# Gated units' input projection as three products of rounded parts

## The edit

The gated units' projection (`half = 0`) is computed as three products of rounded parts. ScalarE copies tokens (`g_up`) and weights (`gw_up`) to rounded high parts. VectorE subtracts them from the originals and writes the rounded low parts over the originals: `g_down` lies on `hT`, `gw_down` on `ws`. The queries, keys, values and branch gates still read plain `hT`, so GpSimd adds high and low part of the tokens back into `hT` after the last step of the gated units. ScalarE waits for all 24 of these additions before it writes queries and keys, which lie where the high parts were. The taps are dealt out anew between the gated units. The expression of a low part is the one that the merge stage uses. Left out of the diff below are offsets added to later semaphore counts and a renamed semaphore.

```diff
@@ -151,6 +151,10 @@
         w_down_first = rounded_at("w_down_first", K, 16, P)
         h_up = [rounded_at(f"h_up{q}", GLU + 1024 * q, 2, 512) for q in range(KD // 2)]
         h_down = [rounded_at(f"h_down{q}", HT + 2 * T * q, 2, T) for q in range(KD // 2)]
+        g_up = [rounded_at(f"g_up{c}", K + T * c, 1, T) for c in range(KD)]
+        g_down = [h_down[c // 2][:, c % 2, :] for c in range(KD)]
+        gw_up = [rounded_at(f"gw_up{i}", Q + 2048 * i, KD, 256) for i in range(2)]
+        gw_down = [rounded_at(f"gw_down{i}", R + 2048 * i, KD, 256) for i in range(2)]
         wo = plain_at("wo_raw", HT, KD, T)[:, :, 0:D]
         wo_conv = rounded_at("wo_conv", CONV, KC, CONV_W)[:, :, 0:D]
         wo_attn = rounded_at("wo_attn", Q, KC, T)[:, :, 0:D]
...
@@ -560,6 +564,12 @@
             nc.gpsimd.memset(eps_zero[0:1, :], 0.0).then_inc(rpb_zero, 1)
             nc.gpsimd.memset(wr, 0.0)
             nc.gpsimd.memset(glu, 0.0).then_inc(pads, 1)
+
+            for tc, (t0, n) in enumerate(TOK):
+                pool.wait_ge(u_ready, 18 + 2 * tc + 2)
+                for c in range(KD):
+                    nc.gpsimd.tensor_tensor(hT[:, c, t0:t0 + n], g_up[c][:, 0, t0:t0 + n].bitcast(F32),
+                                            g_down[c][:, t0:t0 + n].bitcast(F32), ALU.add).then_inc(pool_sum, 1)
             pool.wait_ge(conv_done, 1)
             def bias_rows(hp, h):
...
@@ -712,19 +722,29 @@
             for half in range(2):
-                if half:
-                    pe.wait_ge(u_free, 15)
                 for i in range(0, 2):
                     for jj in range(2):
+                        j = 2 * i + jj
                         pe.wait_ge(ws_in[jj], i * 32 + (64 + 64 * half))
                         for tc, (t0, n) in enumerate(TOK):
+                            if half and j == 0:
+                                pe.wait_ge(u_free, 12 + tc + 1)
                             pe.wait_ge(qk_free if half else u_free, i * 6 + (3 * jj + tc + 1))
                             for h in range(2):
+                                out, cols = bank[2 * tc + h][:, 0:n], slice(P * h, P * h + P)
                                 for k in range(KD):
-                                    if half == i == jj == h == 0:
-                                        pe.wait_ge(h_dve if k % 2 else h_act, 4 * tc + k // 2 + 1)
-                                    last = mm(bank[2 * tc + h][:, 0:n], ws[jj][:, k, P * h:P * h + P], hT[:, k, t0:t0 + n],
-                                              k == 0, k == KD - 1)
+                                    if half:
+                                        if j == h == 0:
+                                            pe.wait_ge(pool_sum, 8 * tc + k + 1)
+                                        last = mm(out, ws[jj][:, k, cols], hT[:, k, t0:t0 + n], k == 0, k == KD - 1)
+                                    else:
+                                        if tc == h == 0 and k % 4 == 0:
+                                            pe.wait_ge(wl_ok, 2 * j + k // 4 + 1)
+                                        if j == h == 0:
+                                            pe.wait_ge(hl_ok, 8 * tc + k + 1)
+                                        mm(out, gw_up[jj][:, k, cols], g_up[k][:, 0, t0:t0 + n], k == 0, False)
+                                        mm(out, gw_up[jj][:, k, cols], g_down[k][:, t0:t0 + n], False, False)
+                                        last = mm(out, gw_down[jj][:, k, cols], g_up[k][:, 0, t0:t0 + n], False, k == KD - 1)
                                 last.then_inc(u_ready, 1)
                             if tc:
                                 ada_turn(5 + tc, i * 4 + (8 * half + 2 * jj + tc + 8))
...
@@ -1216,14 +1236,44 @@
                         A_(dst[:, c, t0:t0 + n], bank[4 + g % 4][:, 0:n], ACT.Identity, bias=Bc[:, c, cnd:cnd + 1],
                            scale=Ac[:, c, cnd:cnd + 1]).then_inc(done, 1)
             act.wait_ge(t1_act, 12)
-            for g, (c, tc) in enumerate(tile_groups()):
-                if g % 2 == 0:
-                    t0, n = TOK[tc]
-                    cnd = 1 if tc == 2 else 0
-                    if tc == 0:
-                        act.wait_ge(mod1_ok, c // 4 + 1)
-                    A_(hT[:, c, t0:t0 + n], hT[:, c, t0:t0 + n], ACT.Identity, bias=sh1[:, c, cnd:cnd + 1],
-                       scale=A1[:, c, cnd:cnd + 1]).then_inc(h_act, 1)
+            def affine(tc, c):
+
+                t0, n = TOK[tc]
+                cnd = 1 if tc == 2 else 0
+                if tc == 0:
+                    act.wait_ge(mod1_ok, c // 4 + 1)
+                A_(hT[:, c, t0:t0 + n], hT[:, c, t0:t0 + n], ACT.Identity, bias=sh1[:, c, cnd:cnd + 1],
+                   scale=A1[:, c, cnd:cnd + 1]).then_inc(h_act, 1)
+
+            def g_hi(tc, cs_):
+
+                t0, n = TOK[tc]
+                for c in cs_:
+                    act.wait_ge(h_dve if c % 2 else h_act, 4 * tc + c // 2 + 1)
+                    A_(g_up[c][:, 0, t0:t0 + n], hT[:, c, t0:t0 + n], ACT.Copy).then_inc(hh_ok, 1)
+
+            def gw_hi(j, half):
+
+                act.wait_ge(ws_in[j % 2], 64 + 32 * (j // 2))
+                ks = slice(4 * half, 4 * half + 4)
+                A_(gw_up[j % 2][:, ks, :], ws[j % 2][:, ks, :], ACT.Copy).then_inc(wh_ok, 1)
+
+            act.wait_ge(t1_ready, 24)
+            affine(0, 0)
+            affine(0, 2)
+            g_hi(0, range(0, 4))
+            gw_hi(0, 0)
+            affine(0, 4)
+            affine(0, 6)
+            g_hi(0, (4, 5))
+            gw_hi(0, 1)
+            g_hi(0, (6, 7))
+            for tc in (1, 2):
+                for c in range(0, KD, 2):
+                    affine(tc, c)
+                g_hi(tc, range(KD))
+            gw_hi(1, 0)
+            gw_hi(1, 1)
             for i in range(0, 2):
@@ -1234,6 +1284,10 @@
                         act.wait_ge(u_free, i * 6 + (m + 2))
                         A_(sg[:, m % 2, 0:n], bank[2 * tc + 1][:, 0:n], ACT.Sigmoid).then_inc(sg_ok, 1)
                         ada_steps(tc, i * 4 + (2 * jj + 8), i * 8 + (16 + 4 * jj))
+                        if tc == 0 and 1 <= 2 * i + jj <= 2:
+                            for part in range(2):
+                                gw_hi(2 * i + jj + 1, part)
+            act.wait_ge(pool_sum, 24)
             for i in range(0, 2):
                 for jj in range(2):
                     for tc, (t0, n) in enumerate(TOK):
@@ -1648,8 +1702,29 @@
             link(V_.scalar_tensor_tensor(out=A1[:, 4:8, :], in0=sc1[:, 4:8, :], scalar=1.0, in1=bcast(CV["n1"] + 4, 4), op0=ALU.add, op1=ALU.mult))
             V_.memset(marks[:, 11:12], 0.0).then_inc(mod1_ok, 1)
             affine(0, (5, 7))
-            affine(1, (1, 3, 5, 7))
-            affine(2, (1, 3, 5, 7))
+
+            def g_lo(tc, cs_):
+
+                t0, n = TOK[tc]
+                for c in cs_:
+                    dve.wait_ge(hh_ok, 8 * tc + c + 1)
+                    V_.tensor_tensor(g_down[c][:, t0:t0 + n], hT[:, c, t0:t0 + n], g_up[c][:, 0, t0:t0 + n].bitcast(F32),
+                                     ALU.subtract).then_inc(hl_ok, 1)
+
+            def gw_lo(j, half):
+
+                dve.wait_ge(wh_ok, 2 * j + half + 1)
+                ks = slice(4 * half, 4 * half + 4)
+                V_.tensor_tensor(gw_down[j % 2][:, ks, :], ws[j % 2][:, ks, :], gw_up[j % 2][:, ks, :].bitcast(F32),
+                                 ALU.subtract).then_inc(wl_ok, 1)
+            g_lo(0, range(0, 4))
+            gw_lo(0, 0)
+            g_lo(0, (4, 5))
+            gw_lo(0, 1)
+            g_lo(0, (6, 7))
+            for tc in (1, 2):
+                affine(tc, (1, 3, 5, 7))
+                g_lo(tc, range(KD))
             def leave(dst, tc_, Ac, Bc, ready, done):
@@ -1685,27 +1760,33 @@
                     steps[0] += 1
             for tc in range(3):
                 gated_unit(0, tc)
-            taps(0, 0, 10)
+                if tc < 2:
+                    gw_lo(1, tc)
+            taps(0, 0, 6)
             gated_unit(1, 0)
-            taps(0, 10, 18)
+            taps(0, 6, 14)
             gated_unit(1, 1)
-            taps(0, 18, 24)
+            gw_lo(2, 0)
+            gw_lo(2, 1)
+            taps(0, 14, 17)
             gated_unit(1, 2)
-            taps(0, 24, TAPS)
-            taps(1, 0, 1)
+            taps(0, 17, 26)
             gated_unit(2, 0)
-            taps(1, 1, 9)
+            taps(0, 26, TAPS)
+            taps(1, 0, 3)
             gated_unit(2, 1)
-            taps(1, 9, 14)
+            gw_lo(3, 0)
+            gw_lo(3, 1)
+            taps(1, 3, 6)
             gated_unit(2, 2)
-            taps(1, 14, 24)
+            taps(1, 6, 15)
             gated_unit(3, 0)
-            taps(1, 24, TAPS)
-            taps(2, 0, 1)
+            taps(1, 15, 23)
             gated_unit(3, 1)
-            taps(2, 1, 6)
+            taps(1, 23, 27)
             gated_unit(3, 2)
-            taps(2, 6, TAPS)
+            taps(1, 27, TAPS)
```

(23 more changed lines are left out.)

## The program it belongs to

```python
h = rms_norm(x, norm1_g) * (1 + scale1) + shift1        # 1280 tokens x 1024
u = h @ w_in                                            # conv input | q, k, v | branch gates
val, gate = split(u[..., :1024])                        # 512 + 512 columns
v = val * sigmoid(gate)                                 # the gated units
v = depthwise_conv(v, width=31, centred) + conv_dw_b
v = silu(layer_norm(v, conv_ln_g, conv_ln_b)) @ w_conv_pw
# ... attention, merge, output projection, then 16 expert-choice SwiGLU experts
```

## Where the time went without the edit

| | value |
|---|---|
| time, median of 3 runs | 2777.97 us (2774.75 to 2778.36) |
| profiled execution | 2777.72 us, span 2775.9 us |
| TensorE busy | 2656.1 us (96%) |
| VectorE busy | 1725.9 us (62%) |
| ScalarE busy | 1284.0 us (46%) |
| GpSimd (POOL) busy | 192.4 us (7%) |
| chain that ended last | PE 90%, DVE 5%, ACT 2% |
| stretch 140 to 210 us | PE 68.98 us busy, DVE 67.37, ACT 5.08, clock 1.00 |
| stretch 210 to 280 us | PE 70.00 us busy, DVE 68.50, ACT 6.63, clock 1.00 |
| stretch 280 to 350 us | PE 70.00 us busy, DVE 14.51, ACT 7.36, clock 1.00 |
| one tap of the convolution (VectorE) | 1583 ns |
| one rounding copy of 128x512 / 128x1024 (ScalarE) | 618 / 1047 ns |

### Profiler output for the unedited kernel

One profiled execution on the slowest core, in us unless ns is written; L12 is line 12 of the kernel. 1 busy time (PEld: TensorE's weight loads), 2 busy tenths in 40 slices (PEclk: granted clock), 3 DMA queues, 4 the chain that ended last, 5 costly groups with the idle time before them and its releaser, 6 DMA issues.

```text
span 2775.9 us, 49590 instructions
## 1 busy us (share of the span) xinstructions
PE 2656.1 (96%) x21723; PEld 2024.0 (73%) x21723; DVE 1725.9 (62%) x2079; ACT 1284.0 (46%) x1867; POOL 192.4 (7%) x180
## 2 busy tenths in 40 slices
PE   6999999999999999869999999999999999999994
PEld 3555577666777897647887788778777877787783
DVE  4699234766434354556676677767667676776664
ACT  4000034555323232255565556656565555555554
POOL 0000011110000000000110011001101110110000
PEclk9999999999999999979999999999999999999997
DMA  8322222000333372277898889789879888898884
GB/s 260 91 90 78 61 56 50 15 1 25 91 100 98 99 202 110 107 243 268 283 298 258 283 291 287 268 281 293 281 265 298 276 282 274 288 296 259 283 276 169
DMA packets 457504, 543.75 MB, mean 196 GB/s; under 512 B 26304, under 2 KB 409387, under 8 KB 457290
## 3 DMA queue, kind: packets, MB, share of 16 engines
q1 hardware_dynamic: 449610, 519.60, 57.2%
q0 software_dynamic: 7680, 20.98, 3.4%
HBM read 513.27 MB, written 27.28 MB: 195 GB/s over the span
## 4 chain that ended last, share of the span: by engine, by line
PE 90%; DVE 5%; ACT 2%; DMA 1%; issue 1%; SPq 0%; POOL 0%; DVEq 0%; POOLq 0%; ACTq 0%
PE bank L658 85%; PE bank L661 4%; DVE arena L1683 2%; DVE arena L1756 1%; DVE arena L1766 1%; ACT arena L1287 1%; DVE arena L2102 0%; DMA arena<-in_x_sample 0%; ACT arena L1291 0%; DMA arena<-xhat,arena 0%; DMA arena<-in_w_attn_o 0%; DMA arena<-in_w_in 0%; DVE arena L1612 0%; DMA yacc<-arena 0%; DMA arena<-yacc 0%
## 5 line engine op out<-in xcount | busy, mean ns | idle before, releaser
L2032 DVE TENSOR_TENSOR slot_lo<-slot,e_hi 128x2048 fp32r<-128x2048 f32 x256 | 579.4, 2289 | 166.3 <-ACT e_hi L1496 162.6
L658 PE MATMUL bank<-arena 128*64 128x128 f32 (+8 forms) x3492 | 636.1, 396 | 19.0 <-ACT arena L1287 5.1
L658 PEld LDWEIGHTS bank<-arena 128*128 128x128 f32 (+3 forms) x3492 | 388.8, 163 | 238.5 <-issue 170.9
L1496 ACT ACTIVATE e_hi<-slot 128x2048 fp32r<-128x2048 f32 x256 | 481.4, 1917 | 0.0
L658 PE MATMUL bank<-e_hi,xe_hi 128*128 128x512 f32 x1024 | 418.0, 408 | 0.0
L658 PE MATMUL bank<-e_hi,xe_lo 128*128 128x512 f32 x1024 | 404.7, 395 | 0.0
L658 PE MATMUL bank<-slot_lo,xe_hi 128*128 128x512 f32 x1024 | 400.2, 391 | 0.0
L658 PE MATMUL bank<-slot,arena 128*32 128x128 f32 (+1 forms) x10240 | 363.6, 297 | 6.1 <-DVE arena L2042 3.5
L658 PEld LDWEIGHTS bank<-slot,arena 128*32 128x32 f32 x10240 | 285.2, 111 | 72.6 <-issue 34.2
L2036 DVE TENSOR_TENSOR slot_lo<-slot,e_hi 128x2048 fp32r<-128x2048 f32 x128 | 289.0, 2291 | 77.8 <-ACT e_hi L1498 77.8
L661 PE MATMUL bank<-arena 128*128 128x128 f32 (+3 forms) x1415 | 202.6, 275 | 54.9 <-DVE arena L1612 12.3
(11 more groups left out here) (231 smaller groups left out, 2878.8 us busy)
## 6 DMA issues: line engine op xcount, KB each, us to landing
slot<-in_w_gate_e SPq DMA_DIRECT2D x128, 1024.0 KB, 5.9
slot<-in_w_up_e SPq DMA_DIRECT2D x128, 1024.0 KB, 9.2
slot<-in_w_down_e SPq DMA_DIRECT2D x128, 1024.0 KB, 6.7
arena<-in_w_in SPq DMA_DIRECT2D x68, 512.0 KB, 5.1
arena<-in_w_ada SPq DMA_DIRECT2D x48, 512.0 KB, 4.8
arena<-in_w_conv_pw SPq DMA_DIRECT2D x24, 256.0 KB, 5.6
arena<-in_w_attn_o SPq DMA_DIRECT2D x24, 256.0 KB, 5.3
yacc<-arena SPq DMA_DIRECT2D x10, 512.0 KB, 2.6
```

Of the source, the lines that this page charges most:

```text
L658: return nc.tensor.matmul(out, lhsT, rhs, start=start, stop=stop)
L1496: A_(halves(e_hi[c % 2])[:, :, rows4, :], halves(slot[q])[:, :, rows4, :], ACT.Copy).then_inc(ehi_ok, 1)
L2032: V_.tensor_tensor(halves(slot_lo[q])[:, :, rows4, :], halves(slot[q])[:, :, rows4, :], halves(e_hi[c % 2])[:, :, rows4, :].bitcast(F32), ...
```

## On the chip

The kernel needs nearly the same time, 0.45% less.

The changed kernel takes 2764.04 us (median of 5, 2761.87 to 2767.57) against 2775.53 us for the kernel before in the same comparison. The ratio is 0.9955 with a 95% interval of 0.9941 to 0.9969: faster by 0.45%, 11.5 us by the medians, where the forecast was 21.

What follows compares the result with a forecast made beforehand. TensorE was taken as the bound through gated units, queries and keys, so its savings show at the end: 26.5 - 3.5 - 1.5 = 21.5 us faster. Forecast 2757 us, range 2750 to 2769.

Steps and rivals of the forecast that it cites:

- GpSimd's additions: Before the queries and keys: first eight take 8 x 1.27 = 10 us against 19 us until TensorE reads them; no cost.
- Saving on TensorE: Gated units: three rounded passes replace two plain ones, saving 22 us on 512-wide and 4.5 us on 256-wide products, 26.5 together.
- Later start: Start of the gated units: ScalarE's rounding and VectorE's subtracting come first, so TensorE starts about 3.5 us later.
- Stall for the last step's weights: Last gated-unit step: its weights' low parts stand behind 34 taps of 1.58 us, so TensorE stalls 1.5 us.
- VectorE off the path: Gated units to keys: VectorE gets some 24 us more work, but its taps end some 40 us ahead of the keys.
- The path to the other side: Additions four times as long beside taps, 5.1 us each; TensorE waits about 22 and 27 us; 2806 us; slower: chance 0.06.

## Review

### Why the prediction was right, and where its sum went wrong

**The main cause.** The kernel is faster because TensorE, which sets the time of the gated units, makes each 512-wide product in three passes 0.23 us apart (0.69 us) instead of two 0.43 us apart (0.86). The stage ended 23.45 us earlier (last sigmoid at 180.26 us instead of 203.71). A fourth short pass, added to the kernel with GpSimd's work on VectorE, lengthened the span by 37.0 us and made the kernel slower than before (2791.7 us against 2777.0): the time of TensorE's passes is what counts, and it reaches the end in full. The measured gain was 11.5 us only, because GpSimd's additions, which put the tokens back, stopped TensorE afterwards. With the same additions on VectorE the kernel took 2753.4 us, 0.9909 of the time before (0.9893 to 0.9926), where the change had 0.9955 (0.9941 to 0.9969).

**Saving on TensorE, forecast 26.5 us: right.** The third of the four steps fell from 37.56 us (sigmoids at 128.60 and 166.16) to 31.13 (117.68 and 148.81), by 6.43 us. From TensorE's first product to the last sigmoid the four took 152.27 us before (51.44 to 203.71) and 125.96 after (54.30 to 180.26), 26.3 us less.

**Later start, forecast 3.5 us: right within a microsecond.** TensorE began 2.9 us later, behind the weights' low part.

**Stall for the last step's weights, forecast 1.5 us: too much.** The second half of their low part was ready at 150.24 us, and the last step took 31.45 us against 31.13 in the one before: 0.3 us.

**VectorE off the path, its taps done 40 us ahead of the keys: right, with less room.** Its taps ended at 311.8 us, 28 us ahead of the last keys at 340.3. The taps that ran beside GpSimd's additions cost VectorE about 16 us, an estimate (with 12.6 us of additions on VectorE itself the taps ended at 308.7 us, so without any they would end near 296).

**GpSimd's additions: this step failed, in two ways.** The forecast took 1.27 us for one, from additions that ran in another stage, and compared the first eight, 10 us, with the 19 us until TensorE reads them; it put the cost at nothing. First, beside the taps each took 2.5 us, and each tap 2.5 instead of 1.58. In a kernel whose taps were held back while GpSimd added, the additions took 1.26 us, and 2.48 where nine earlier taps still ran. Even so the first eight took about 20 us (8 x 2.53), and TensorE did not stand still for them. Second, the consumer that counted was not TensorE but ScalarE: it waited for all 24 additions, to 215.6 us, ahead of its first query tile, and TensorE could work on two token tiles, 28 us, before it needed a modulation row from behind that wait. The prediction did not name this wait, though the change had added it. TensorE stopped for 7.7 us and then ran for some four microseconds at a granted clock of 0.50, the level of 1.2 GHz. Over queries and keys that came to 8.6 us (from 23.45 saved to 14.84). With ScalarE waiting tile by tile, and the additions as slow as ever, the kernel took 2755.8 us; with the taps held back, and so the additions faster, it took 2752.6. Queries and keys took 150.2 us there and 160.0 in the changed kernel. Of these 9.8 us the stop is 7.7, and the other 2.1 fit the half clock behind it.

**The path to the other side.** The forecast had named additions slowed by the taps as the way to a slower kernel, at four times their length and 2806 us. The slowing was real; the factor was two, so it cost a part of the gain and not all of it, and it came by ScalarE's wait, which that path did not have. The 22 and 27 us that TensorE was to wait for the additions themselves did not come: with ScalarE's wait relaxed, TensorE's own waits for them were 1.6 us.

The forecast of 2757 us lies 7 us under the measured 2764, which the range of 2750 to 2769 holds. That it is no further off is in part luck, as two errors ran against each other. Without the loss behind the additions the kernel takes 2753, 25.9 us less than the 2778.5 of the kernel before beside it, so the rest of the sum, 21.5, was some 4 us too cautious. Of these, 2 us lie in the gated units (23.45 us saved at their end, where 26.5 - 3.5 - 1.5 = 21.5 was forecast), and 1.2 in the queries and keys, which took 150.2 us with the taps held back (180.28 to 330.50) and 151.4 before (203.71 to 355.11), where TensorE had waited 1.0 us for a gated unit; the change also made that wait go tile by tile, which the forecast did not count. The last microsecond is not explained by a run.

### What to carry to other kernels

Price a float32 product by the distance between its passes in the trace, at the width that it will have: here three rounded passes beat two plain ones by a fifth at 512 columns and by a sixth at 256, and four lose. Before moving work to GpSimd, look at what VectorE runs at that time; if both read two operands from SBUF, as here, take the price of the two together, and ask whether VectorE could do it itself in less time than it loses. And when new work ends a chain, look for every wait on it, and for what else stands behind that wait in the same engine's program.

### What the hardware showed that was not expected

- A 128x512 addition on GpSimd and a 128x1310 tap on VectorE slow each other: 1.26 to 2.5 us and 1.58 to 2.5 us. The 256-wide addition went from 0.72 to 1.92 us.
- In a stop of TensorE of 7.7 us (209.3 to 217.05 us) the granted clock fell from 1.00 to 0.50, the level of 1.2 GHz, and it stayed there while TensorE had begun to work again, to 220 us; it was 1.00 from 222 us. With ScalarE waiting tile by tile TensorE stood for 1.6 us in two parts, and the clock stayed at 1.00. Four windows of the changed kernel (us, then busy time of PE, PEld, DVE, ACT and POOL, clock, DMA share, GB/s):

```profile
212.00:214.00 2.00, 0.00 (x0) 0.00 (x0) 1.96 (x2) 0.00 (x0) 2.00 (x3) 1.00 0.00 0
214.00:216.00 2.00, 0.00 (x0) 0.00 (x0) 1.97 (x2) 0.36 (x1) 1.60 (x1) 0.54 0.00 0
...
218.00:220.00 2.00, 2.00 (x18) 0.73 (x17) 1.96 (x2) 0.18 (x2) 0.00 (x0) 0.50 0.00 0
...
222.00:224.00 2.00, 2.00 (x11) 1.76 (x10) 1.96 (x2) 0.00 (x0) 0.00 (x0) 1.00 1.08 376
```

- Weight loads of 0.19 us did not set the pace of 256-wide passes, which start 0.12 us apart: the loads overlap each other in the trace.
